# The input norm's bias left out of h for the first three blocks, and recurrence restarts by a zero root scale

### Which function is being tuned?

```python
h = layer_norm(x, ln_in_g, ln_in_b)                    # x: 1 x 2048 x 1024, float32
z = h @ w_in + b_in                                    # split into q, k, v, xl, gl (512 each)
y_attn = chunk_band_attention(q, k, v, rel_table)      # own chunk of 64 and 8 before it
xl = causal_dwconv(xl, lconv_w, lconv_b)               # width 4
r = sigmoid(blockdiag(xl, w_a) + b_a)
i = sigmoid(blockdiag(xl, w_x) + b_x)
log_a = -8 * r * softplus(-lam);  a = exp(log_a)
u = sqrt(-expm1(2 * log_a)) * (i * xl)
h_t = a_t * h_(t-1) + u_t                              # the recurrence, over all 2048 tokens
mix = concat(y_attn, h * gelu(gl)) @ w_out + b_out
h = layer_norm(ALPHA * h + mix);  out = layer_norm(ALPHA * h + conv_gated_ffn(h))
```

### Which lines change?

For blocks 0 to 2 (`PLAIN = 3`, 1152 tokens) h is written without the norm's bias: ScalarE writes the high part with a zero bias, VectorE writes the low part directly, and GpSimd's addition is gone. The bias, split in two parts, is put into two extra columns of h behind block 0, and the products of block 0 run over 258 columns; the last column gives the bias's share of xl, from which ScalarE makes the bias columns of the evacuations for blocks 0 to 2. Blocks 3 and 4 are made as before. The scan no longer multiplies single columns of `decay` by `keep`; instead the root is taken in pieces cut at multiples of 256 tokens, each with the scale `alive`, which is 0 ahead of the sequence's start and 0.25 behind it.

```diff
+PLAIN = 3
@@ GpSimd
             def h_low(b, k):
-                i = KD * b + k
+                if b < PLAIN:
+                    return
+                i = KD * (b - PLAIN) + k
@@ ScalarE
+                bias = 0.0 if b < PLAIN else col("b0", k)
                 nc.scalar.activation(hT_hi[:, k, h_cols(b)], turn_bank(i)[:, 0:BLOCKS[b][1]], ACT.Identity,
-                                     scale=col("g0", k), bias=col("b0", k)).then_inc(h_hi_done, 1)
+                                     scale=col("g0", k), bias=bias).then_inc(h_hi_done, 1)
...
+                if s < NA:
+                    extra = bank(2 + s % 2)[:, n:n + 1]
+                    own.did(nc.scalar.activation(xl_bias[:, 0, c:c + 1], extra, ACT.Identity,
+                                                 bias=col("b_in", 3 * NA + c)))
+                    own.did(nc.scalar.activation(conv0[:, 0, c:c + 1], extra, ACT.Identity,
+                                                 scale=col("taps", NA * (CW - 1) + c), bias=conv0[:, 1, c:c + 1]))
+                    own.wait()
+                late = int(b >= PLAIN)
+                bias = col("b_in", 3 * NA + c) if late else xl_bias[:, 0, c:c + 1]
...
                 act.wait_ge(recur_ready, NA * b + NA)
-                nc.scalar.activation(state[:, :, 0:n], state[:, :, 0:n], ACT.Sqrt, scale=0.25
-                                     ).then_inc(root_done, 1)
+                b0 = BLOCKS[b][0]
+                for i in range(b0 // OWN, (b0 + n - 1) // OWN + 1):
+                    at = slice(max(OWN * i - b0, 0), min(OWN * i + OWN - b0, n))
+                    step = nc.scalar.activation(state[:, :, at], state[:, :, at], ACT.Sqrt, scale=col("alive", i))
+                step.then_inc(root_done, 1)
...
+            act.wait_ge(consts_in, 16)
+            for at in range(2):
+                step = nc.scalar.activation(hT_hi[:, :, BLOCKS[0][1] + at], cols[:, COLS["b0"]:COLS["b0"] + KD], ACT.Copy)
+            step.then_inc(b0_split, 1)
@@ VectorE
                 n = BLOCKS[b][1]
+                if b < PLAIN:
+                    v.scalar_tensor_tensor(hT_lo[:, k, h_cols(b)], turn_bank(i)[:, 0:n], col("g0", k),
+                                           f32(hT_hi[:, k, h_cols(b)]), ALU.mult, ALU.subtract
+                                           ).then_inc(h_plain_done, 1)
+                    return
+                if i >= KD * PLAIN + 2:
+                    dve.wait_ge(h_lo_done, i - KD * PLAIN - 1)
...
-                for o, i in STARTS[b]:
-                    own.did(v.tensor_scalar(decay[:, c, o:o + 1], decay[:, c, o:o + 1], col("keep", i), None,
-                                            ALU.mult))
-                own.wait()
                 dve.wait_ge(u_done, s + 1)
...
+            dve.wait_ge(b0_split, 1)
+            for at in range(2):
+                step = v.tensor_tensor(out=hT_lo[:, :, BLOCKS[0][1] + at], in0=cols[:, COLS["b0"]:COLS["b0"] + KD],
+                                       in1=f32(hT_hi[:, :, BLOCKS[0][1] + at]), op=ALU.subtract)
+            step.then_inc(b0_split, 1)
@@ TensorE
-                n = BLOCKS[b][1]
+                n = BLOCKS[b][1] + (HALO if b == 0 else 0)
+                at = slice(BLOCKS[b][2], BLOCKS[b][2] + n)
...
-                        pe.wait_ge(h_lo_done, KD * b + k + 1)
+                        wait_h_low(pe, b, k)
```

More of the change, by code:

```diff
@@ L64 @@
 for _name, _n in (("g0", KD), ("b0", KD), ("b_in", 20), ("taps", CW * NA), ("conv_b", NA), ("b_a", NA),
-                  ("b_x", NA), ("lam", NA), ("keep", CORES), ("far", HEADS), ("far_halo", 1)):
+                  ("b_x", NA), ("lam", NA), ("keep", CORES), ("alive", CORES), ("far", HEADS), ("far_halo", 1)):
     COLS[_name] = _at
@@ L278, in program @@
     z_shift = m.little("z_shift", [3, 1])
-    conv0 = m.little("conv_bias", [NA])
+    conv0 = m.little("conv_bias", [2, NA])
+    xl_bias = m.little("xl_bias", [2, NA])
     var_eps = m.little("var_eps", [3, 1])
@@ L331, in program @@
     w_hi_done, w_lo_dve, w_lo_pool = map(sem, ("w_hi_done", "w_lo_dve", "w_lo_pool"))
-    (var_ready, rstd_ready, z_ready, turned, h_hi_done, h_part_done, h_lo_done, xl_done, xl_in, xl_ready,
+    (var_ready, rstd_ready, z_ready, turned, h_hi_done, h_part_done, h_lo_done, h_plain_done, b0_split, xl_done, xl_in, xl_ready,
      conv_done, xc_hi_done, xc_lo_done, gates_done, gate_act_done, recur_ready, root_done, u_done,
@@ L335, in program @@
         "var_ready", "rstd_ready", "z_ready", "turned", "h_hi_done", "h_part_done", "h_lo_done",
-        "xl_done", "xl_in", "xl_ready", "conv_done", "xc_hi_done", "xc_lo_done", "gates_done",
+        "h_plain_done", "b0_split", "xl_done", "xl_in", "xl_ready", "conv_done", "xc_hi_done", "xc_lo_done", "gates_done",
         "gate_act_done", "recur_ready", "root_done", "u_done", "scan_done"))
@@ L366, in wait_place @@
             if i == 1:
-                eng.wait_ge(h_lo_done, NBLK * KD)
+                eng.wait_ge(h_lo_done, (NBLK - PLAIN) * KD)
                 eng.wait_ge(recur_ready, UNITS - 2)
@@ L399, in turn_bank, with wait_h_low, wait_turn_read @@
         return bank((0, 1, 4, 5, 6, 7, 0, 1)[i] if i < KD else i % 2)
+    def wait_h_low(eng, b, k):
+        if b < PLAIN:
+            eng.wait_ge(h_plain_done, KD * b + k + 1)
+        else:
+            eng.wait_ge(h_lo_done, KD * (b - PLAIN) + k + 1)
+    def wait_turn_read(eng, i):
+        if i < KD * PLAIN:
+            eng.wait_ge(h_plain_done, i + 1)
+        else:
+            eng.wait_ge(h_part_done, i - KD * PLAIN + 1)
     def norm_tiles(s):
@@ L731, in xl_evacuate @@
                     act.wait_ge(conv_done, s - 1)
+                if s < NA:
[7 more added lines that the diff above has]
+                bias = col("b_in", 3 * NA + c) if late else xl_bias[:, 0, c:c + 1]
                 nc.scalar.activation(xl[:, s % 2, CW - 1:CW - 1 + n], bank(2 + s % 2)[:, 0:n], ACT.Identity,
-                                     bias=col("b_in", 3 * NA + c)).then_inc(xl_in, 1)
+                                     bias=bias).then_inc(xl_in, 1)
                 if s >= 3:
@@ L738, in xl_evacuate @@
                 nc.scalar.activation(xc[s % 3][:, 0:n], bank(2 + s % 2)[:, 0:n], ACT.Identity,
-                                     scale=col("taps", NA * (CW - 1) + c), bias=conv0[:, c:c + 1]
+                                     scale=col("taps", NA * (CW - 1) + c), bias=conv0[:, late, c:c + 1]
                                      ).then_inc(xc_in, 1)
@@ L947, in h_partial @@
                 dve.wait_ge(h_hi_done, i + 1)
-                if i >= 2:
-                    dve.wait_ge(h_lo_done, i - 1)
                 n = BLOCKS[b][1]
+                if b < PLAIN:
+                    v.scalar_tensor_tensor(hT_lo[:, k, h_cols(b)], turn_bank(i)[:, 0:n], col("g0", k),
[4 more added lines that the diff above has]
+                    dve.wait_ge(h_lo_done, i - KD * PLAIN - 1)
                 v.scalar_tensor_tensor(h_part[:, i % 2, 0:n], turn_bank(i)[:, 0:n], col("g0", k),
@@ L1014, in biases @@
                 tap = cols[:, COLS["taps"] + NA * (CW - 1):COLS["taps"] + NA * CW]
-                chain(v.tensor_tensor(out=conv0[:, :], in0=b_xl, in1=tap, op=ALU.mult))
-                chain(v.tensor_tensor(out=conv0[:, :], in0=conv0[:, :],
+                chain(v.tensor_tensor(out=conv0[:, 1, :], in0=b_xl, in1=tap, op=ALU.mult))
+                chain(v.tensor_tensor(out=conv0[:, 1, :], in0=conv0[:, 1, :],
                                       in1=cols[:, COLS["conv_b"]:COLS["conv_b"] + NA], op=ALU.add))
@@ L1283, in turn @@
                     before = i - 6 if i < KD else i - 2
-                    pe.wait_ge(h_part_done, before + 1)
+                    wait_turn_read(pe, before)
                 for n, t in enumerate(TILE_OF_BLOCK[b]):
@@ L1291, in xl_product @@
                 b, c = divmod(s, NA)
-                n = BLOCKS[b][1]
+                n = BLOCKS[b][1] + (HALO if b == 0 else 0)
+                at = slice(BLOCKS[b][2], BLOCKS[b][2] + n)
                 if s >= 2:
                     pe.wait_ge(xc_in, s - 1)
+                if s == 0:
+                    pe.wait_ge(b0_split, 2)
                 for k in range(KD):
                     if c == 0:
-                        pe.wait_ge(h_lo_done, KD * b + k + 1)
+                        wait_h_low(pe, b, k)
                     if s == 0 and k % 2 == 0:
@@ L1300, in xl_product @@
                     last = three_passes(nc.tensor, bank(2 + s % 2)[:, 0:n], wxl_hi[:, k, bass.ts(c, P)],
-                                        wxl_lo[:, k, bass.ts(c, P)], hT_hi[:, k, h_cols(b)],
-                                        hT_lo[:, k, h_cols(b)], k == 0, k == KD - 1)
+                                        wxl_lo[:, k, bass.ts(c, P)], hT_hi[:, k, at],
+                                        hT_lo[:, k, at], k == 0, k == KD - 1)
                 last.then_inc(xl_done, 1)
@@ L1331, in bank_free @@
                 if gr < 2:
-                    pe.wait_ge(h_part_done, NBLK * KD)
```

(5 more changed lines are left out.)

### What does the profiler show before the change?

The page is one execution under the profiler, slowest core; times in us unless marked ns, Lnnn a source line. Parts: engine busy times, 40 slices in busy tenths (PEclk is TensorE's granted clock), DMA queues, the critical chain, the costliest instruction groups (busy, mean ns, idle before and its releaser), DMA issues.

```text
span 625.9 us, 8676 instructions; the slowest of 8 cores (620.9 to 625.9 us)
## 1 busy us (share of the span) xinstructions
PE 531.0 (85%) x3151; PEld 473.9 (76%) x3151; DVE 466.0 (74%) x725; ACT 314.8 (50%) x489; POOL 289.0 (46%) x360
## 2 busy tenths in 40 slices
PE   0578888886999978689968889968899999999990
PEld 0478777686879868568857888868899999999970
DVE  4889898998687595751268855569988889888846
ACT  2446676968487552521256552036465555555510
POOL 4777959967361295162023322003554544554402
PEclk9869989989899998999999979979999999999996
DMA  8903060000002314412012135046565555565301
GB/s 228 327 24 102 0 203 0 1 1 2 0 1 81 114 34 136 135 30 105 8 35 69 35 119 184 0 165 193 158 196 181 192 175 195 176 198 172 131 1 67
DMA packets 18368, 65.29 MB, mean 104 GB/s; under 512 B 2179, under 2 KB 2579, under 8 KB 18326
## 3 DMA queue, kind: packets, MB, share of 16 engines
q1 hardware_dynamic: 18326, 64.75, 32.4%
HBM read 63.69 MB, written 1.05 MB: 103 GB/s over the span
## 4 chain that ended last, share of the span: by engine, by line
PE 51%; DVE 19%; POOL 13%; issue 7%; ACT 6%; DMA 3%; SPq 1%; POOLq 0%; DVEq 0%; ACTq 0%
PE pair L183 12%; PE pair L184 11%; PE pair L185 11%; PE pair L1490 9%; PE pair L1443 6%; POOL z L541 3%; DVE xc L964 2%; POOL hT_lo L554 2%; DMA z<-in_x 2%; DVE neg_max L1158 2%; POOL state L590 2%; POOL rstd L527 2%; POOL xc_lo L582 2%; DVE h_part L951 1%; DVE ring_lo L916 1%
## 5 line engine op out<-in xcount | busy, mean ns | idle before, releaser
L183 PE MATMUL pair<-h1T_hi,ffn_hi 128*128 128x258 f32 x352 | 100.7, 286 | 0.5 <-DVE h1T_lo L1205 0.5
L184 PE MATMUL pair<-h1T_lo,ffn_hi 128*128 128x258 f32 x352 | 100.1, 285 | 0.0
L185 PE MATMUL pair<-h1T_hi,ffn_lo 128*128 128x258 f32 x352 | 100.1, 284 | 0.0
L547 POOL TENSOR_TENSOR ffn_lo<-raw,ffn_hi 128x1024 fp32r<-128x1024 f32 x20 | 49.0, 2449 | 64.8 <-ACT ffn_hi L716 64.8
L716 ACT ACTIVATE ffn_hi<-raw 128x1024 fp32r<-128x1024 f32 x66 | 69.5, 1055 | 13.1 <-DMA raw<-in_weights 12.9
L183 PEld LDWEIGHTS pair<-h1T_hi,ffn_hi 128*128 128x128 f32 x352 | 67.4, 191 | 1.5 <-DVE h1T_lo L1205 0.6
L184 PEld LDWEIGHTS pair<-h1T_lo,ffn_hi 128*128 128x128 f32 x352 | 67.7, 192 | 0.9
L185 PEld LDWEIGHTS pair<-h1T_hi,ffn_lo 128*128 128x128 f32 x352 | 67.2, 191 | 0.0
L183 PE MATMUL pair<-hT_hi,wxl_hi 128*128 128x384 f32 (+2 forms) x160 | 58.5, 365 | 4.3 <-DVE wxl_lo L916 2.6
L916 DVE TENSOR_TENSOR ffn_lo<-raw,ffn_hi 128x1024 fp32r<-128x1024 f32 x46 | 56.1, 1223 | 5.5 <-ACT ffn_hi L716 5.5
L184 PE MATMUL pair<-hT_lo,wxl_hi 128*128 128x384 f32 (+2 forms) x160 | 57.6, 360 | 0.0
(11 more groups left out here) (200 smaller groups left out, 1500.6 us busy)
## 6 DMA issues: line engine op xcount, KB each, us to landing
raw<-in_weights SPq DMA_DIRECT2D x95, 512.0 KB, 4.1
z<-in_x SPq DMA_DIRECT2D x16, 512.0 KB, 8.5
gain<-in_ln_g SPq DMA_DIRECT2D x2, 512.0 KB, 6.3
shift<-in_ln_b SPq DMA_DIRECT2D x2, 512.0 KB, 6.7
out<-z SPq DMA_DIRECT2D x2, 512.0 KB, 2.6
gain<-in_ln_in_g SPq DMA_DIRECT2D x1, 512.0 KB, 11.0
shift<-in_ln_in_b SPq DMA_DIRECT2D x1, 512.0 KB, 12.6
b_out<-in_b_out SPq DMA_DIRECT2D x1, 512.0 KB, 4.4
```

The lines of the kernel that those rows point to most:

```text
L183: pe.matmul(out, w_hi, x_hi, start=start, stop=False)
L184: pe.matmul(out, w_hi, x_lo, start=False, stop=False)
L185: return pe.matmul(out, w_lo, x_hi, start=False, stop=stop)
L547: g.tensor_tensor(out=lo, in0=raw[:, j % RAW_SLOTS, :], in1=f32(hi), op=ALU.subtract).then_inc(w_lo_pool, 1)
```

### How long did it take before?

| | |
|---|---|
| time, median of 3 | 627.87 us (627.83 to 627.93) |
| profiled execution | 627.74 us, span of its slowest core 625.9 us |
| spans of the cores | 620.9 to 625.9 us |
| granted TensorE clock, die 0 and die 1 | 0.960, 0.954 |
| busy over the span | TensorE 85%, VectorE 74%, ScalarE 50%, GpSimd 46% |

### What was expected?

In the front, up to about 200 us, TensorE was taken to wait for the in-order chain of the other three engines. The terms -1 - 4 - 4 + 1 + 0.5 = -7.5 us gave 620.4 us, range 614.0 to 626.0.

### Faster or slower?

Run time went down by 1.1%.

The changed kernel takes 0.9887 of the time before (95% interval 0.9853 to 0.9921), which is about 620.8 us; its profiled execution took 620.09 us. The medians of all runs (625.68 against 627.85 us) stand closer, since two of the four timed runs of the changed kernel, 630.32 and 644.96 us, have cores of one die at a lower clock; the ratio leaves them out.

The account below looks back on a forecast made before the run.

Parts of the forecast that it names:

- the term of -4 us for the products: Scans: dropping 28 one-column VectorE products and 16 drains frees 13 us, 3.5 to 5 us on the path, say 4.
- the terms for additions and reads together: Front: -1 us for block 0's bias additions, -4 for those of blocks 1 and 2, +1 for added ScalarE reads.
- The additions of block 0: GpSimd's bias additions, 5.8 us: about 1 us gained, as the first product waits for split weights and VectorE's constants follow.
- The additions of blocks 1 and 2: GpSimd's bias additions: of 12.6 us perhaps a third on the path, 4 us gained, since TensorE and VectorE stand close behind.
- The reads added on ScalarE: Two small reads and a wait ahead of each of the first four evacuations: 2.5 us, about 1 us on the path.
- the split roots: ScalarE's roots become ten instructions for five: +1.1 us, half of it on the path.
- The rival of the prediction: TensorE's rate with clock drops bounds the front, ScalarE's additions count in full: 631.5 us; slower had chance 0.06.

Follow-up runs that it names:

- the restart half: Kernel before without the 28 products on `decay`, with the root in ten pieces with the scale `alive`, h's bias additions kept; 627.2 us, ratio 0.9991.

### Why was the prediction right, and which terms of its sum were wrong?

**The size of the whole was right.** 620.4 us was forecast, with 614 to 626 as the range; by the ratio the change takes 620.8 us. That the sum came out at -7.5 us where -7.1 was measured is luck in part: of the term of -4 us for the products nearly nothing came about, and the terms for additions and reads together were 3 us too small.

**The main cause.** The gain comes from taking 24 bias additions out of GpSimd's in-order queue. With the bias half of the change alone, products on `decay` and undivided roots kept, the kernel took 620.54 us against 627.51, ratio 0.9887, the same as the whole change. With the change whole but GpSimd still making 24 additions of the same shapes, into scratch that nobody reads, it took 627.75 us, ratio 1.0002. So it is not the shorter way from VectorE's low part to TensorE's product that pays, but GpSimd's place in the order and the time it spends there: behind each pair of additions stand the norm of the next tiles, the low part of the convolved values and `u`. The waits from 20 to 103 us show it; before:

```profile
PEld pair L1286 <- POOL z L541: 7.7, 4, 4.1
DVE xc L964 <- POOL conv_tail L575: 5.8, 5, 1.9
```

after:

```profile
PEld pair L1327 <- POOL z L557: 1.3, 1, 1.3
DVE xc L1004 <- POOL conv_tail L593: 3.2, 4, 1.4
```

and with the additions into scratch:

```profile
PEld pair L1338 <- POOL z L560: 8.8, 4, 5.2
DVE xc L1015 <- POOL conv_tail L602: 6.0, 5, 1.8
```

TensorE's turns wait 7.7 us for normed tiles, then 1.3, then 8.8 again; VectorE's convolutions wait 5.8, 3.2 and 6.0 us for the head of xl that GpSimd writes.

**The additions of block 0 were the term sized too small.** They were put at 1 us, since split weights and VectorE's constants would hold the next work anyway. The old chain has more of them:

```profile
22.34 0.49 POOL hT_lo L554
...
23.51 0.49 POOL hT_lo L554
...
24.67 2.95 POOL hT_lo L554 x2
```

One of the last two took 2.49 us, where the shortest took 0.48, beside two VectorE subtractions over the weights that ran from 24.95 to 27.36 us; the norm of the next tile follows it in GpSimd's queue. These are 3.9 us, and by the median of the cores the first gate activation starts at 45.0 us before and at 42.0 after, 3.0 us earlier. With the bias half alone it starts at 43.1; the four kernels with additions in the queue have 45.0 to 46.0. So this share is 2 to 4 us, with some of block 1's first four additions in it. The forecast's argument holds for the rest: after, the chain from 25.4 to 33 us is VectorE's, two low parts of weights, a row of small steps on the rates, the gate weights.

**The additions of blocks 1 and 2 came out at the 4 us forecast, by a guess.** They were put at 12.6 us, a third of it on the path, because TensorE and VectorE stood close behind. They took 10.9 us. The old chain had the pieces to add up:

```profile
43.67 1.15 POOL hT_lo L554 x2
...
69.15 1.36 POOL hT_lo L554 x2
...
77.23 1.72 POOL hT_lo L554 x2
```

These are 4.2 us, all absent after. From the first gate activation to the start of the last scan of block 0, each of the eight cores takes 39.8 to 40.2 us before and 35.8 after: 4.0 us. Behind that point little is gained. From there to the end of the first scan of block 1 five cores take 25.1 us before, three take 25.9 to 26.2, and with the bias half alone all take 25.2. The three are those whose granted clock fell in that stretch, the slowest core among them (0.83 from 80 to 90 us, products of 0.43 us in the chain where others have 0.23). After, three cores have a drop of the same kind later (0.83 from 90 to 100 us on the slowest), where TensorE also waits, and take 25.1 us like the rest.

**The reads added on ScalarE did not show by themselves.** They were forecast at 1 us on the path, the split roots at another 0.5. The two reads ahead of each of the first four evacuations take 0.26 and 0.35 us, 2.4 us for the eight, close to the 2.5 us that the prediction had with the wait. What they cost on the path is contained in the 7.1 us and was not measured by itself. The forecast of the bias half was thus -1 - 4 + 1 = -4 us, and it measured -7.1. The split roots cost more than forecast where the traces allow a reading, some 0.7 to 0.9 us between GpSimd's first `u` of block 1 and the end of the last scan.

**The step that failed: the products on `decay`.** The prediction took 13 us of VectorE's time away and booked 4 us of it on the path, because the chain showed a drain of 0.47 us between product and scan. The 13 us was too large already: the products kept VectorE busy for 4.7 us, and a wait for them stood ahead of 3 scans (1.5 us), not 16. With only the products replaced by split roots the kernel took 627.2 us against 627.51, ratio 0.9991 (0.9977 to 1.0006), where the forecast had it 3.5 us below; without the products and with nothing in their place it took 628.76, ratio 1.0017 (0.9984 to 1.005). In the traces their absence is worth some 0.25 us. The timeline of two scans of block 1 shows where the 0.8 us a scan (product and drain) went. Before:

```profile
109.82 1.28 POOL L582 TENSOR_TENSOR xc_lo<-xc,xc_hi 128x512 fp32r<-128x512 f32 x1
109.97 0.32 DVE L991 TENSOR_SCALAR decay<-decay,cols 128x1 f32<-128x1 f32 x2
110.33 1.59 DVE L999 TENSOR_TENSOR_SCAN state<-decay,carry,state 128x384 f32<-128x384 f32 x1
...
111.06 1.68 POOL L590 TENSOR_TENSOR state<-state,inflow 128x384 f32<-128x384 f32 x1
...
112.83 1.29 DVE L999 TENSOR_TENSOR_SCAN state<-decay,carry,state 128x384 f32<-128x384 f32 x1 [0.48 <-DVE decay L991]
```

After:

```profile
102.55 1.28 POOL L600 TENSOR_TENSOR xc_lo<-xc,xc_hi 128x512 fp32r<-128x512 f32 x1
102.68 1.96 DVE L1035 TENSOR_TENSOR_SCAN state<-decay,carry,state 128x384 f32<-128x384 f32 x1
103.79 1.65 POOL L608 TENSOR_TENSOR state<-state,inflow 128x384 f32<-128x384 f32 x1
...
105.48 1.35 DVE L1035 TENSOR_TENSOR_SCAN state<-decay,carry,state 128x384 f32<-128x384 f32 x1 [0.65 <-POOL state L608]
```

Count from the start of GpSimd's `xc_lo`. The first scan starts at +0.51 us before and at +0.13 after, but ends at +2.10 and at +2.09: it runs 1.96 us instead of 1.59. The second starts within 0.1 us of the end of GpSimd's `u`, at +3.01 and at +2.93, and ends at +4.30 and at +4.28. So the products and the drain lay in the shadow of GpSimd twice, once under an instruction that the scan doesn't depend on. The wait is the same with another name, "DVE decay" before and "POOL state" after.

The Trainium skill, page "SBUF — State Buffer", section "Who interferes with whom", says that a VectorE instruction with two SBUF inputs contends with a GpSimd instruction that reads SBUF; by the same page's section "Summary: rules for kernel authors" the second one to issue is blocked until the first is through. The trace agrees in the main: the scan reads two tiles, GpSimd's subtraction reads two as well, and the scan ends 0.82 us after that subtraction (111.92 less 111.10, 104.64 less 103.83), whether it started 0.51 or 0.13 us into it. On all eight cores of both traces the first scans of a pair in block 1 end 0.80 to 0.83 us after it. The shortest scan of 384 columns takes 1.02 us, so about 0.2 us of it does go on beside the subtraction or its end.

**The rival of the prediction didn't come about.** It had TensorE's own rate bound the front, the relief turn into waits elsewhere and the time rise to 631.5 us. For the restart half the first part is what happened; the front as a whole was not bound by TensorE's rate, since TensorE's busy time from 20 to 103 us rose from 64.8 to 69.3 us of the same 83 on the slowest cores.

### What carries over to other kernels?

Where several engines run in-order queues, price a removed instruction by what stands behind it in its own queue: add up its pieces in the chain (3.9 + 4.2 us here, for 7.1 gained) instead of taking a share of its busy time or a mean duration. Compare the same span of work on every core, and not only the slowest core of each trace: that told 4.0 us of gain from where a clock drop fell. A drain or small step ahead of an instruction that waits for another engine anyway is worth nothing, even when the chain names it, since the chain names only the wait that came last; look at when the other engine's work ends before booking it. The test for such a claim is cheap: put the removed work back with nobody reading it; here the 24 additions into scratch took the time back to 627.75 us.

### What did the runs show of the hardware?

- A scan of 384 columns that starts under a GpSimd subtraction of 512 columns didn't profit from an earlier start: started 0.38 us earlier, it ran 0.37 us longer (1.96 us instead of 1.59). A VectorE duration read from a trace can thus hold waiting for GpSimd.
- ScalarE's reads of one column from PSUM took 0.26 us (bias column) and 0.35 us (with a scale and a bias column), and GpSimd's addition of 256, 384 and 512 columns into scratch 0.73, 0.59 and 0.79 us in the mean: the order isn't that of the widths, since single additions stretch beside VectorE's work. Before, of the eight additions of 256 columns the shortest took 0.48 us and one took 2.49, ending 0.26 us after two VectorE subtractions with two SBUF inputs each (24.95 to 27.36 us), of which the first had started 0.2 us ahead of it.
